# Down products with column blocks in the column groups, combines of 32 rows in four row groups, and the last down in pieces of the contraction

## The chip, the cores and the metric

The kernel runs on one core of a Trainium2 chip. The metric is the time of one execution in microseconds (us), as the median of several runs. Times inside an execution come from one profiled execution and count from its start. PE is TensorE (PEld its weight loads), DVE is VectorE, ACT is ScalarE, SP is SyncE, whose queue (SPq) issues nearly all DMA.

## What is computed

One layer of a decoder for 256 tokens of width 2048, in float32: two mixers side by side (HGRN2 and MoBA), a mixture of 32 experts, and a gate by per-layer embeddings. The change touches the experts and what follows them:

```
# hier_moe: each token picks one of 4 groups and 2 of its 8 experts
def expert_block(args):
    xr, e = args                       # rows of the expert's tokens
    return (silu(xr @ w_gate[e]) * (xr @ w_up[e])) @ w_down[e]
y = zeros((N, D)).at[tok_pad].add(yb * w_pad[:, None])
...
x = x + hier_moe(rmsnorm(x, norm_ffn_g), ...)
hp = rmsnorm(x, norm_ple_g)
x = x + sigmoid(hp @ w_ple_gate) * (p @ w_ple_proj)
return rmsnorm(x, norm_final_g)
```

w_gate and w_up are (2048, 512) for each expert, w_down is (512, 2048): 4 MiB each.

## The kernel before

The kernel first streams the dense weights (to about 740 us), then makes one pass for each expert (32 here, pass m = 0 to 31, at most WIN = 32 tokens each), and last the gate of the per-layer embedding, called the gate stage here. Each engine has its own program; they meet in semaphores.

A pass on PE (expert, from L1700): gate products (half_hidden, L1656: 16 products of a 128x32 stationary and 512 columns, four at a time in the four column groups of the array, each group summing four of the 16 parts of the contraction), then the combines of the pass before (L1687), then up products (the same into acc[1]), turning of the combine weights (L1673), the gathering of the next pass's tokens (dispatch, L1641), the folding of the four partial sums with the identity (folded, L1665), and the down products (L1718). The down products of before: for each of four blocks n of 512 output columns, the four parts c of the contraction go to the four column groups, so that the result in `big` (four PSUM banks) is four blocks of 32 rows, one partial sum each. ACT copies blocks 0 and 1 into y_sb (L735), DVE blocks 2 and 3 (L1264). A combine v (block n = v // 2, token half t = v % 2) multiplies sel_T (128 rows: the 32 weights repeated four times) with the 128 rows of y_sb, which also sums the four parts; DVE adds the result into y_t (add, L1272). There are eight combines, into four banks; combines 4 to 7 wait for the adds that empty them.

Weights come by SP: in pass m, when the gate products are done, gate weights of the next pass are asked for (L347, slot_e); after up products the next up (L350, slot_b), after down products the next down (L353, slot_c, in hT_all). Each slot holds 4 MiB and one load.

The last pass (last_expert): combines 0 to 3 of pass 30 stand ahead of its gate products, 4 to 7 behind. Its down weights come in four pieces (L428) by output block: last_down(n), L1746, needs piece n; ACT copies block n (L765), last_combine (L1755) follows for that block, while the next block's down runs. add_last (DVE, L1305) sums into y_t; turn_last(c) (PE, L1432) transposes four 128-column chunks j of y_t once adds 2c and 2c+1 are done. turned_hi (ACT, L542) and turned_lo (DVE, L871) split each chunk into two fp32r parts h_hi and h_lo.

The gate stage: 32 bites of 1024 weight columns per partition, 8 for each of 4 output blocks. hi_ple (ACT, L528) and lo_ple (DVE, L895) split a bite, PE takes 12 products of it (L1438 to L1440), 2.7 us. Bite b < 8 of the first block needs chunks 2b and 2b+1 of h. ACT's queue is written by hand: bite b's conversion, then for b = 4 to 7 two squares of y_t (part_squares, L488), then the root, then a sigmoid (L787) of a finished block. Four banks of bite buffers let ACT be three bites ahead.

## Time and profile before

| | us |
|---|---|
| median of 3 runs | 1760.52 (1759.72 to 1760.55) |
| the profiled execution | 1759.53 |
| its span | 1757.7 |
| PE busy | 1612.5 (92%) |
| DVE busy | 789.2 (45%) |
| ACT busy | 524.9 (30%) |

The page of the profile cuts the span in 40 slices of 43.9 us. Each digit is the busy share in tenths, and the last line is what DMA moved:

```profile
PE   7999999999999999999888888889888889888997
DMA  9443444444455568599999999999999999999851
GB/s 380 171 189 144 150 178 163 180 174 161 175 208 197 191 270 360 222 399 411 433 432 430 431 435 432 432 430 431 433 433 431 432 430 433 433 432 431 369 192 65
```

The passes over the experts are slices 18 to 38. A busy share is an average; which engine sets the time is read from the waits.

### The profile page before, as it was taken

To read this page: it belongs to the slowest core of one execution; us is meant where nothing else is said; L and a number is where in the kernel's file an instruction comes from. 1 tells how busy PE (TensorE), PEld (TensorE's weight loads), DVE (VectorE), ACT (ScalarE), POOL (GpSimd) and SP (SyncE) were. 2 spreads that over 40 slices of the span, in tenths; PEclk is the share of its full clock that TensorE was granted. 3 is DMA by queue.
4 is the path that set the end of the run, shared out by engine and by line. 5 is a ranking of instruction groups with operands and counts; after the bars stand their busy time and mean duration, and the time that the engine had idled before them with its cause. 6 is when DMAs were issued, how large, how long until landed. Compare 5 with 4: busy or idle time off the path is not lost.

```text
span 1757.7 us, 21340 instructions
## 1 busy us (share of the span) xinstructions
PE 1612.5 (92%) x8726; PEld 977.5 (56%) x8726; DVE 789.2 (45%) x1137; ACT 524.9 (30%) x755; POOL 7.6 (0%) x6
## 2 busy tenths in 40 slices
PE   7999999999999999999888888889888889888997
PEld 5888888888888888733332333233333233333486
DVE  5456666565555565454323332333332333233465
ACT  6443434455544344421111101111101110101364
POOL 0000000000010000000000000000000000000000
PEclk9999999999999999999898988999988998899999
DMA  9443444444455568599999999999999999999851
GB/s 380 171 189 144 150 178 163 180 174 161 175 208 197 191 270 360 222 399 411 433 432 430 431 435 432 432 430 431 433 433 431 432 430 433 433 432 431 369 192 65
DMA packets 28274, 559.06 MB, mean 318 GB/s; under 512 B 3265, under 2 KB 3649, under 8 KB 5569
## 3 DMA queue, kind: packets, MB, share of 16 engines
q1 hardware_dynamic: 28080, 558.31, 76.7%
q8 instruction: 37, 0.61, 0.1%
q14 instruction: 13, 0.10, 0.0%
q10 hardware_dynamic: 144, 0.04, 0.0%
HBM read 556.24 MB, written 2.10 MB: 318 GB/s over the span
## 4 chain that ended last, share of the span: by engine, by line
PE 61%; DMA 35%; ACT 1%; DVE 1%; issue 1%; SPq 1%; DVEq 0%; ACTq 0%
DMA arena<-in_w_gate 31%; PE acc L1438 12%; PE acc L1439 12%; PE acc L1440 12%; PE acc L1656 10%; PE big L1687 2%; PE big L1718 2%; PE big L1438 2%; PE big L1440 2%; PE big L1439 2%; PE big L1493 1%; DMA slot_b<-in_w_up 1%; DMA work<-in_masks 1%; DMA hT_all<-in_w_down 1%; PE big L1617 1%
## 5 line engine op out<-in xcount | busy, mean ns | idle before, releaser
L888 DVE TENSOR_TENSOR bite_lo<-ring,bite_hi 128x1024 fp32r<-128x1024 f32 x239 | 293.6, 1245 | 214.3 <-ACT bite_hi L505 213.6
L1438 PE MATMUL acc<-bite_hi,hT_hi 128*128 128x512 f32 x832 | 329.6, 396 | 13.5 <-DVE bite_lo L875 6.6
L505 ACT ACTIVATE bite_hi<-ring 128x1024 fp32r<-128x1024 f32 x239 | 252.3, 1059 | 292.1 <-PE acc L1440 288.4
L1439 PE MATMUL acc<-bite_hi,hT_lo 128*128 128x512 f32 x832 | 325.5, 391 | 0.0
L1440 PE MATMUL acc<-bite_lo,hT_hi 128*128 128x512 f32 x832 | 325.3, 391 | 0.0
L1272 DVE TENSOR_TENSOR ring<-ring,big 128x512 f32<-128x512 f32 x240 | 165.2, 688 | 243.0 <-PE big L1687 243.0
L1656 PE MATMUL acc<-arena,small 128*32 128x512 f32 x1024 | 149.4, 737 | 93.8 <-DMA arena<-in_w_gate 91.5
L1687 PE MATMUL big<-work,small 128*128 128x512 f32 x496 | 221.4, 599 | 0.7 <-ACT work L735 0.7
L1438 PEld LDWEIGHTS acc<-bite_hi,hT_hi 128*128 128x128 f32 x832 | 157.2, 189 | 50.3 <-DVE bite_lo L888 10.3
L1440 PEld LDWEIGHTS acc<-bite_lo,hT_hi 128*128 128x128 f32 x832 | 157.2, 189 | 33.1
L1439 PEld LDWEIGHTS acc<-bite_hi,hT_lo 128*128 128x128 f32 x832 | 157.3, 189 | 31.3
L1687 PEld LDWEIGHTS big<-work,small 128*128 128x128 f32 x496 | 91.6, 190 | 131.3 <-issue 129.5
L1656 PEld LDWEIGHTS acc<-arena,small 128*32 128x32 f32 x1024 | 36.6, 131 | 204.6 <-DMA arena<-in_w_gate 114.4
L1718 PE MATMUL big<-hT_all,small 128*32 128x512 f32 x928 | 129.3, 708 | 17.9 <-DVE small L1258 11.4
L1656 PE MATMUL acc<-slot_b,small 128*32 128x512 f32 x992 | 114.6, 603 | 2.6 <-DMA slot_b<-in_w_up 2.6
L718 ACT ACTIVATE small<-acc 128x512 f32<-128x512 f32 x32 | 19.2, 600 | 314.9 <-PE acc L1656 314.9
L1264 DVE COPY work<-big 128x512 f32<-128x512 f32 x62 | 39.9, 686 | 147.2 <-PE big L1718 147.2
L735 ACT ACTIVATE work<-big 128x512 f32<-128x512 f32 x62 | 33.7, 594 | 186.4 <-PE big L1718 186.4
L1718 PEld LDWEIGHTS big<-hT_all,small 128*32 128x32 f32 x928 | 33.0, 126 | 91.0 <-issue 91.0
L713 ACT ACTIVATE small<-acc 128x512 f32<-128x512 f32 x32 | 19.1, 597 | 214.1 <-PE acc L1656 214.1
L1656 PEld LDWEIGHTS acc<-slot_b,small 128*32 128x32 f32 x992 | 29.7, 110 | 82.8 <-issue 79.4
L1220 DVE TENSOR_TENSOR small<-acc,lrn 128x512 f32<-128x512 f32 x32 | 22.1, 692 | 90.1 <-PE acc L1649 90.1
(298 smaller groups left out, 1425.8 us busy)
## 6 DMA issues: line engine op xcount, KB each, us to landing
arena<-in_w_gate SPq DMA_DIRECT2D x31, 4096.0 KB, 23.2
ring<-in_halves SPq DMA_DIRECT2D x60, 2048.0 KB, 7.7
slot_b<-in_w_up SPq DMA_DIRECT2D x30, 4096.0 KB, 22.6
hT_all<-in_w_down SPq DMA_DIRECT2D x29, 4096.0 KB, 22.8
arena<-in_halves SPq DMA_DIRECT2D x6, 2048.0 KB, 8.0
xtok<-in_x SPq DMA_DIRECT2D x4, 1024.0 KB, 12.6
arena<-in_w_up SPq DMA_DIRECT2D x1, 4096.0 KB, 17.4
slot_a<-in_w_down SPq DMA_DIRECT2D x1, 4096.0 KB, 13.4
```

The lines of the kernel that those rows point to most:

```text
L505: nc.scalar.activation(bite_hi[:, BITE * buf:BITE * (buf + 1)], src, ACT.Copy).then_inc(hi_ready, 1)
L735: nc.scalar.activation(y_sb[:, 512 * k:512 * (k + 1)], big[:, 512 * k:512 * (k + 1)], ACT.Copy).then_inc(s["rows_act"], 1)
L888: tt(bite_lo[:, at], ring[g // PER_HALF % RING][:, quarter:quarter + BITE], bite_hi[:, at].bitcast(F32), ALU.subtract).then_inc(lo_ready, 1)
L1220: tt(win.rearrange("p (n b) s -> p b n s", n=4), acc[0][:, :].rearrange("p (b n s) -> p b n s", b=4, n=4), learnt("g_ffn").rearrange("p (n ...
L1264: nc.vector.tensor_copy(y_sb[:, 512 * k:512 * (k + 1)], big[:, 512 * k:512 * (k + 1)])\
L1272: tt(ys, x_t[v % 2][:, w] if first else ys, big[:, 512 * (v % 4):512 * (v % 4 + 1)], ALU.add)\
L1438: mm(dst, x_hi, y_hi, start=start, stop=False)
L1439: mm(dst, x_lo, y_hi, start=False, stop=False)
L1440: return mm(dst, x_hi, y_lo, start=False, stop=stop)
L1656: ins = mm(bank[rows, :], win[:, k, :], w[:, FE * k:FE * (k + 1)], start=k < TILES, stop=k >= DC - TILES)
L1687: mm(big[:, 512 * (v % 4):512 * (v % 4 + 1)], sel_T[:, t, :], y_sb[:, 512 * n:512 * (n + 1)], start=True, stop=True).then_inc(s["filled"], 1)
L1718: ins = mm(big[rows, 512 * n:512 * (n + 1)], hid[:, c, :], w_d[:, D * n + 512 * c:D * n + 512 * (c + 1)], start=True, stop=True)
```

## The change

- Down products: the loop over the contraction part c is outside, the output block n inside. Block n goes to column group n, and the four parts c are summed in PSUM, all in one bank, acc[1]. The result is 32 rows of block n in rows 32n to 32n+31, complete.
- rows_out: one copy of ACT, 512 columns wide, into y_sb (now 512 columns). DVE copies nothing.
- Combines: v is now (n = v % 4, t = v // 4), with the 32 rows of block n of sel_T and y_sb, so row group n of the array. Combines 4 to 7 write the banks of 0 to 3 and wait for their adds.
- last_expert: all eight combines of pass 30 stand behind the gate products.
- The last down: four pieces by contraction part, then one copy, last_combine 0, 2, 4, 1, 3, 5, then turn_last(0). turn_last(1) comes between the token halves of bite 1, turn_last(2) and last_combine 6 and 7 behind bite 2, turn_last(3) behind bite 4.
- ACT: turned_hi of chunks 0 to 3 after bite 0, of 4 to 11 after bite 3, of 12 to 15 after bite 5's conversion. DVE's order of adds, turned_lo and lo_ple follows.
- The first 2 MiB of the gate stage come as one bite of 512 KiB and the rest.
- The host lays w_down out by contraction part (`rows(w_exp_down, FC)`), the same bytes per partition and load.

```diff
             return big[:, 512 * (v % 4):512 * (v % 4 + 1)]
+        LAST_ORDER = (0, 2, 4, 1, 3, 5, 6, 7)
+
         def last_bank(v):
-            if v < 2:
-                return acc[v][:, :]
-            return mid[:, 512 * (v - 2):512 * (v - 1)] if v < 4 else big[:, 512 * (v - 4):512 * (v - 3)]
+            n, t = v // 2, v % 2
+            if n == 1:
+                return acc[t][:, :]
+            return big[:, 1024 + 512 * t:1536 + 512 * t] if n else mid[:, 512 * t:512 * (t + 1)]
         def turned_at(n, j):
             bank = j // 2 % 2
             at = 256 * (j % 2)
-            return acc[bank][:, at:at + 256] if j // 4 % 2 == 0 else mid[:, 512 * bank + at:512 * bank + at + 256]
+            return mid[:, 512 * bank + at:512 * bank + at + 256] if j // 4 % 2 == 0 else acc[bank][:, at:at + 256]
         def x_bank(t):
...
             def load_ple(i):
                 if i >= RING:
                     sp.wait_ge(lo_ready, DENSE + PER_HALF * (i - RING + 1))
+                if i == 0:
+                    sp.dma_start(ple_ring[0][:, 0:BITE], halves[DENSE_HALVES][:, 0:BITE]).then_inc(ple_first_in, 16)
+                    sp.dma_start(ple_ring[0][:, BITE:HALF], halves[DENSE_HALVES][:, BITE:HALF]).then_inc(ple_in[0], 16)
+                    return
                 sp.dma_start(ple_ring[i % RING], halves[DENSE_HALVES + i]).then_inc(ple_in[i % RING], 16)
             for i in range(RING):
...
             def hi_ple(b):
                 half, at = b // PER_HALF, BITE * (b % PER_HALF)
-                if b % PER_HALF == 0:
+                if b == 0:
+                    act.wait_ge(ple_first_in, 16)
+                elif b == 1 or b % PER_HALF == 0:
                     act.wait_ge(ple_in[half % RING], landed(half))
                 if b < LAST:
                     act.wait_ge(bite_used, DENSE + b - BUFS + 1)
...
             def rows_out(m):
                 act.wait_ge(down_done, m + 1)
-                for k in range(2):
-                    nc.scalar.activation(y_sb[:, 512 * k:512 * (k + 1)], big[:, 512 * k:512 * (k + 1)],
-                                         ACT.Copy).then_inc(s["rows_act"], 1)
+                nc.scalar.activation(y_sb, acc[1][:, :], ACT.Copy).then_inc(s["rows_act"], 1)
             def expert(m):
...
             up_out(last)
             turned_weights(last)
             silu(last)
-            for n in range(4):
-
-                act.wait_ge(piece_done, n + 1)
-                nc.scalar.activation(y_sb[:, 512 * n:512 * (n + 1)], big[:, 512 * n:512 * (n + 1)],
-                                     ACT.Copy).then_inc(s["rows_act"], 1)
+            rows_out(last)
             act.wait_ge(up_done, last + 1)
             act.wait_ge(gate_done, last + 1)
-            for c in range(2):
-                hi_ple(c)
-                turned_hi(2, learnt("g_ple"), (4 * c, 4 * c + 4))
-            hi_ple(2)
-            hi_ple(3)
-            turned_hi(2, learnt("g_ple"), (8, DC))
+            hi_ple(0)
+            turned_hi(2, learnt("g_ple"), (0, 4))
+            for b in range(1, 4):
+                hi_ple(b)
+            turned_hi(2, learnt("g_ple"), (4, 12))
             def gate(v):
...
             for b in range(LAG + 1, N_PLE * IN_BITES + LAG):
                 if b < N_PLE * IN_BITES:
                     hi_ple(b)
+                if b == LAG + 2:
+                    turned_hi(2, learnt("g_ple"), (12, DC))
                 if b < AT_ROOT:
                     for v in (2 * (b - LAG - 1), 2 * (b - LAG) - 1):
                         act.wait_ge(s["added"], last * 8 + (COUNTED + v + 1))
...
                 dve.wait_ge(s["silu_done"], m + 1)
                 tt(hid, silu_v, up_T, ALU.mult).then_inc(s["hid_ready"], 1)
-            def rows_out(m):
-
-                dve.wait_ge(down_done, m + 1)
-                for k in range(2, 4):
-                    nc.vector.tensor_copy(y_sb[:, 512 * k:512 * (k + 1)], big[:, 512 * k:512 * (k + 1)])\
-                        .then_inc(s["rows_dve"], 1)
-
             def add(m, v, first=False):
                 dve.wait_ge(s["filled"], m * 8 + (COUNTED + v + 1))
-                w = slice(512 * (v // 2), 512 * (v // 2 + 1))
-                ys = y_t[v % 2][:, w]
-                tt(ys, x_t[v % 2][:, w] if first else ys, big[:, 512 * (v % 4):512 * (v % 4 + 1)], ALU.add)\
+                w = slice(512 * (v % 4), 512 * (v % 4 + 1))
+                ys = y_t[v // 4][:, w]
+                tt(ys, x_t[v // 4][:, w] if first else ys, big[:, w], ALU.add)\
                     .then_inc(s["added"], 1)
             def expert(m, first=False, begin=False):
...
             def add_last(v):
-                dve.wait_ge(s["filled"], last * 8 + (COUNTED + v + 1))
+                dve.wait_ge(s["filled"], last * 8 + (COUNTED + LAST_ORDER.index(v) + 1))
                 ys = y_t[v % 2][:, 512 * (v // 2):512 * (v // 2 + 1)]
                 tt(ys, ys, last_bank(v), ALU.add).then_inc(s["added"], 1)
...
                 tt(times_g[:, at:at + 512], ys, g_fin[:, 512 * n:512 * (n + 1)], ALU.mult).then_inc(s["times_g_ready"], 1)
             g_ple = learnt("g_ple")
-            for v in range(4):
-                add_last(v)
-            turned_lo(2, g_ple, (0, 2))
-            for v in range(4, 6):
-                add_last(v)
+            add_last(0)
+            add_last(1)
             lo_ple(0)
-            turned_lo(2, g_ple, (2, 4))
-            for v in range(6, 8):
-                add_last(v)
-            turned_lo(2, g_ple, (4, 6))
+            turned_lo(2, g_ple, (0, 4))
             lo_ple(1)
-            turned_lo(2, g_ple, (6, 8))
+            add_last(2)
+            add_last(3)
             lo_ple(2)
+            add_last(4)
+            add_last(5)
+            turned_lo(2, g_ple, (4, 8))
             lo_ple(3)
-            turned_lo(2, g_ple, (8, DC))
+            turned_lo(2, g_ple, (8, 12))
+            add_last(6)
+            add_last(7)
             for b in range(LAG + 1, N_PLE * IN_BITES + LAG):
                 if b < N_PLE * IN_BITES:
                     lo_ple(b)
+                if b == LAG + 2:
+                    turned_lo(2, g_ple, (12, DC))
                 if b == AT_ROOT:
                     mean_squares(2)
                     factors(2)
...
             def combine(m, v):
+                n, t = v % 4, v // 4
                 if v == 0:
                     pe.wait_ge(s["selT_out"], m + 1)
-                if v < 2:
-                    pe.wait_ge(s["rows_act"], m * 2 + (ROWS_FROM + v + 1))
-                elif v < 4:
-                    pe.wait_ge(s["rows_dve"], m * 2 + (ROWS_FROM + v - 1))
-                if v >= 4:
+                    pe.wait_ge(s["rows_act"], m + (ROWS_FROM + 1))
+                if t:
                     pe.wait_ge(s["added"], m * 8 + (COUNTED + v - 3))
-                n, t = v // 2, v % 2
-                mm(big[:, 512 * (v % 4):512 * (v % 4 + 1)], sel_T[:, t, :], y_sb[:, 512 * n:512 * (n + 1)],
+                rows = slice(WIN * n, WIN * (n + 1))
+                mm(big[:, 512 * n:512 * (n + 1)], sel_T[rows, t, :], y_sb[rows, :],
                    start=True, stop=True).then_inc(s["filled"], 1)
+
+            def down(w_d, c):
+
+                for n in range(TILES):
+                    rows = slice(WIN * n, WIN * (n + 1))
+                    ins = mm(acc[1][rows, :], hid[:, c, :], w_d[:, D * c + 512 * n:D * c + 512 * (n + 1)],
+                             start=c == 0, stop=c == FC - 1)
+                return ins
             def expert(m, slots, landed_at, begin=False):
...
                 folded(1)
                 pe.wait_ge(down_in, landed_at[2])
                 pe.wait_ge(s["hid_ready"], m + 1)
-                if not begin:
-                    pe.wait_ge(s["added"], m * 8 + (COUNTED + -8))
-                for n in range(4):
-                    for c in range(FC):
-                        rows = slice(WIN * c, WIN * (c + 1))
-                        ins = mm(big[rows, 512 * n:512 * (n + 1)], hid[:, c, :],
-                                 w_d[:, D * n + 512 * c:D * n + 512 * (c + 1)], start=True, stop=True)
+                for c in range(FC):
+                    ins = down(w_d, c)
                 ins.then_inc(down_done, 1)
             def last_expert(last):
-                for v in range(4):
-                    combine(last + (-1), v)
                 pe.wait_ge(s["win_ready"], last + 1)
                 pe.wait_ge(e_in, last * 16)
                 half_hidden(acc[0], slot_e).then_inc(gate_done, 1)
-                for v in range(4, 8):
+                for v in range(8):
                     combine(last + (-1), v)
                 pe.wait_ge(b_in, last * 16)
                 pe.wait_ge(s["hid_ready"], last)
...
                 folded(1)
                 pe.wait_ge(s["hid_ready"], last + 1)
-            def last_down(n):
-
-                pe.wait_ge(piece_in[n], 16)
-                for c in range(FC):
-                    ins = mm(big[WIN * c:WIN * (c + 1), 512 * n:512 * (n + 1)], hid[:, c, :],
-                             slot_c[:, D * n + 512 * c:D * n + 512 * (c + 1)], start=True, stop=True)
-                ins.then_inc(piece_done, 1)
-
             def last_combine(last, v):
-                pe.wait_ge(s["rows_act"], last * 2 + (ROWS_FROM + v // 2 + 1))
-                if v >= 4:
-                    pe.wait_ge(s["rows_act"], last * 2 + (ROWS_FROM + v - 3))
-                mm(last_bank(v), sel_T[:, v % 2, :], y_sb[:, 512 * (v // 2):512 * (v // 2 + 1)],
-                   start=True, stop=True).then_inc(s["filled"], 1)
+                n, t = v // 2, v % 2
+                if v == 0:
+                    pe.wait_ge(s["rows_act"], last + (ROWS_FROM + 1))
+                if n == 3:
+                    pe.wait_ge(s["added"], last * 8 + (COUNTED + 5 + t))
+                rows = slice(WIN * n, WIN * (n + 1))
+                mm(last_bank(v), sel_T[rows, t, :], y_sb[rows, :], start=True, stop=True).then_inc(s["filled"], 1)
             dispatch(0)
             turn_window(0)
...
             with pe.Fori(2, PROJECT_AT) as m:
                 expert(m, steady, (m * 16, m * 16, m * 16))
-            pe.wait_ge(s["rows_act"], 2 * PROJECT_AT + ROWS_FROM)
-            pe.wait_ge(s["rows_dve"], 2 * PROJECT_AT + ROWS_FROM)
+            pe.wait_ge(s["rows_act"], PROJECT_AT + ROWS_FROM)
             with pe.Fori(PROJECT_AT, last) as m:
                 expert(m, steady, (m * 16, m * 16, m * 16))
             last_expert(last)
-            last_down(0)
-            last_down(1)
-            last_combine(last, 0)
-            last_combine(last, 1)
-            last_down(2)
-            last_combine(last, 2)
-            last_combine(last, 3)
-            last_down(3)
+            for c in range(FC):
+                pe.wait_ge(piece_in[c], 16)
+                ins = down(slot_c, c)
+            ins.then_inc(down_done, 1)
+            for v in LAST_ORDER[:6]:
+                last_combine(last, v)
             turn_last(0, last)
-            last_combine(last, 4)
-            last_combine(last, 5)
-            turn_last(1, last)
-            last_combine(last, 6)
-            last_combine(last, 7)
+
             def ple_products(b, t):
                 i, k2 = b // IN_BITES, 2 * (b % IN_BITES)
...
                 pe.wait_ge(lo_ready, DENSE + b + 1)
                 for t in range(TT):
                     ple_products(b, t)
-                if b < 2:
-                    turn_last(b + 2, last)
+                    if b == 1 and t == 0:
+                        turn_last(1, last)
+                if b == 2:
+                    turn_last(2, last)
+                    last_combine(last, 6)
+                    last_combine(last, 7)
+                if b == 4:
+                    turn_last(3, last)
             for t in range(TT):
                 for b in range((N_PLE - 1) * IN_BITES, N_PLE * IN_BITES):
                     if t == 0:
...
-    by_column = a(w_exp_down[0]).reshape(EXPERTS, FC, P, 4, 512).transpose(0, 2, 3, 1, 4).reshape(EXPERTS, P, -1)
-                  w_down=by_column, g_final=a(norm_final_g).reshape(1, D))
+                  w_down=rows(w_exp_down, FC), g_final=a(norm_final_g).reshape(1, D))
```

## Rows read from the trace of the kernel before

**Rows 1.** The chain of work that ended last: shares of the span by engine.

```profile
PE 61%; DMA 35%; ACT 1%; DVE 1%; issue 1%; SPq 1%; DVEq 0%; ACTq 0%
```

**Rows 2.** Windows: us, busy PE, PEld, DVE, ACT, POOL; clock, DMA share, GB/s.

```profile
1200.00:1300.00 100.00, 89.46 (x560) 34.47 (x556) 34.55 (x65) 12.63 (x26) 0.00 (x0) 0.94 1.01 433
```

**Rows 3.** Timeline of PE in a pass: start, duration, operation, count [idle before].

```profile
1247.22 5.34 PE L1656 MATMUL acc<-arena,small 128*32 128x512 f32 x32 [3.83 <-DMA arena<-in_w_gate]
1252.49 7.13 PE L1687 MATMUL big<-work,small 128*128 128x512 f32 x16
1259.56 3.64 PE L1656 MATMUL acc<-slot_b,small 128*32 128x512 f32 x32
...
1268.28 3.64 PE L1718 MATMUL big<-hT_all,small 128*32 128x512 f32 x32 [0.57 <-DVE small L1258]
1276.35 6.25 PE L1656 MATMUL acc<-arena,small 128*32 128x512 f32 x32 [4.43 <-DMA arena<-in_w_gate]
```

**Rows 4.** Timeline of PE behind the projection of pass 16.

```profile
1197.60 3.64 PE L1656 MATMUL acc<-arena,small 128*32 128x512 f32 x32 [1.45 <-ACT proj_all L689]
```

**Rows 5.** Timeline of SP's queue: the issues of down(2) and gate(3).

```profile
783.76 0.33 SPq L353 DMA_DIRECT2D hT_all<-in_w_down  x1
795.92 0.35 SPq L347 DMA_DIRECT2D arena<-in_w_gate  x1
```

**Rows 6.** DMA issues of those two: size, us from issue to landing.

```profile
hT_all<-in_w_down SPq DMA_DIRECT2D x1, 4096.0 KB, 14.8
...
arena<-in_w_gate SPq DMA_DIRECT2D x1, 4096.0 KB, 13.5
```

**Rows 7.** Windows, in the first passes.

```profile
790.00:800.00 10.00, 10.00 (x66) 3.83 (x59) 4.99 (x11) 1.68 (x3) 0.00 (x0) 1.00 0.93 372
```

**Rows 8.** Timeline of PE from the last gate products to the gate stage.

```profile
1626.02 3.64 PE L1656 MATMUL acc<-arena,small 128*32 128x512 f32 x32 [1.57 <-DMA arena<-in_w_gate]
...
1635.89 5.34 PE L1656 MATMUL acc<-slot_b,small 128*32 128x512 f32 x32 [2.60 <-DMA slot_b<-in_w_up]
...
1644.73 1.92 PE L1746 MATMUL big<-hT_all,small 128*32 128x512 f32 x16 [0.47 <-DVE small L1258]
1646.59 1.98 PE L1755 MATMUL acc<-work,small 128*128 128x512 f32 x4
...
1658.20 0.47 PE L1438 MATMUL big<-bite_hi,h_hi 128*128 128x512 f32 x1 [0.39 <-DVE ple_lo L895]
...
1661.04 1.03 PE L1432 MATMUL acc<-cst,ring 128*128 128x128 f32 x8
```

**Rows 9.** Timeline of ACT in the last pass and the gate stage.

```profile
1645.86 0.60 ACT L765 ACTIVATE work<-big 128x512 f32<-128x512 f32 x1 [2.18 <-PE big L1746]
...
1653.98 1.56 ACT L542 ACTIVATE h_hi<-acc,lrn 128x256 fp32r<-128x256 f32 x4
...
1661.68 1.57 ACT L542 ACTIVATE h_hi<-acc,lrn 128x256 fp32r<-128x256 f32 x4 [1.83 <-PE acc L1432]
...
1666.98 1.08 ACT L528 ACTIVATE bite_hi<-arena 128x1024 fp32r<-128x1024 f32 x1
...
1669.16 1.07 ACT L528 ACTIVATE bite_hi<-arena 128x1024 fp32r<-128x1024 f32 x1
...
1748.74 0.69 ACT L787 ACTIVATE ring<-big,stat 128x512 f32<-128x512 f32 x1 [5.85 <-PE big L1440]
```

**Rows 10.** Timeline of DVE in the same stretch.

```profile
1647.75 0.69 DVE L1305 TENSOR_TENSOR ring<-ring,acc 128x512 f32<-128x512 f32 x1 [3.07 <-PE acc L1755]
...
1654.85 0.88 DVE L871 SCALAR_TENSOR_TENSOR h_lo<-acc,lrn,h_hi 128x256 fp32r<-128x256 f32 x2 [2.64 <-ACT h_hi L542]
1655.64 1.28 DVE L1305 TENSOR_TENSOR ring<-ring,big 128x512 f32<-128x512 f32 x2
1656.84 1.22 DVE L895 TENSOR_TENSOR ple_lo<-arena,bite_hi 128x1024 fp32r<-128x1024 f32 x1
...
1686.88 1.22 DVE L895 TENSOR_TENSOR ple_lo<-ring,bite_hi 128x1024 fp32r<-128x1024 f32 x1
```

10 lines of the change are left out of this document (4 added, 6 removed).

## The prediction

> **What bounds the kernel now.** I read the chain of work that ended last first: PE holds 61% of it and loads 35% [rows 1]; the loads are those of the experts' weights, in the passes over the experts from about 750 to 1645 us. The windows of 100 us then show what limits those passes: DMA is busy the whole time at 433 GB/s while PE is busy 89% of it [rows 2]. A pass needs three loads of 4.19 MB, so 9.7 us each and 29.1 us together. The timeline of PE in one pass gives the same period from gate to gate (1247.22 to 1276.35) and shows 3.83 and 4.43 us of waiting for the gate weights ahead of it [rows 3]. How deep that cover is shows at pass 16, where the 12 extra products of the projection made PE late: the gate products start at 1197.60 after a wait for ACT and none for DMA [rows 4], and the window around it still moves 433 GB/s [rows 2]. So what a pass costs PE is nothing to the time as long as it stays under 29 us; what counts is the stretch before the loads have become the bound, the last pass, and the stage of the gate of the per-layer embedding behind it.
>
> **The change, part by part.** *The passes.* Down products stay 16 of one shape (3.64 us) and gain sums in PSUM, as the gate products of the same shape have them now at 3.64 us: nothing. The eight combines cost PE 7.13 us [rows 3], 0.88 each. No row has products of 32 contraction rows in four row groups. The nearest are those in four column groups: 16 in 3.64 us, 0.23 each against 0.88, so four in 0.91. Upper bound: no overlap, 0.88 each. I take the nearest, 0.91. The fifth combine then waits for the first add, since it writes the same bank. Add starts 1.16 us after its combine starts (1646.59 to 1647.75) [rows 8, 10], four adds in a row take 0.64 each [rows 10], so the eighth combine may start at 1.16 + 4 x 0.64 = 3.7 and ends at 4.6 us: 2.5 us less for PE, not 5. DVE loses its two copies, ACT one of two. All of it lies in the wait for DMA and gives nothing there.
>
> The Trainium skill (TensorE: Matmul & The Clock Gate, Measured speedup vs the span model) has four row groups at 3.07 times, not 4; four combines would then be an estimated 1.15 us. No row here shows it.
>
> *The first passes.* There PE is ahead of nothing: it issues the loads too late. Gate(3) is asked for at 795.92, when down(2), asked for at 783.76, had 2.6 us to go (it landed 14.8 us after its issue, at 798.6) [rows 5, 6]; gate(3) landed at 809.4, 10.8 us behind it and not 9.7. The window 790 to 800 moves 372 GB/s [rows 7], 1.4 us of traffic short of 433. With combine(0) 2.5 us shorter that issue comes at 793.4, and the next two also earlier. The later loads move up by 1.1 us (bounds: 0, if PE's clock falls there, and 2.6, twice the window's loss, as the windows beside it run a little low too).
>
> *The last pass.* Gate(31) landed at 1626.02 and up(31) at 1635.89 [rows 8]; with 1.1 less these are 1624.9 and 1634.8. Today four of pass 30's combines run ahead of the gate products, in the wait. The change puts all eight behind them. The gate products after waits of 3.8 and 4.4 us took 5.34 and 6.25 us [rows 3], at the lower clock for part; the wait here is about 6 us, so I take 6.1: end 1631.0, combines to 1635.6, and up(31) starts there, 0.3 us earlier than now. Today it takes 5.34 us, after 2.60 us of idling [rows 8]; behind a full stretch of combines it took 3.64 [rows 3]. The wait is gone, so I take 3.64: in all 2.0 us gained (0.3 if the clock stays low).
>
> *From the last hidden layer to the first product of the gate stage.* Now 1644.73 to 1658.20, 13.5 us [rows 8]. New: 16 down products, ACT's read 3.7 us after their start (a group of four was read 1.13 us after its start, 1644.73 to 1645.86, and three more groups come at some 0.86 each [rows 8, 9]), combine 0.73 behind (1645.86 to 1646.59), v=0, 2, 4 together and v=1 0.9 later, its add 1.16 behind and 0.69 long, transposes 0.1 later, their first copy 0.64 behind (1661.04 to 1661.68), h_lo 0.87 behind that (1653.98 to 1654.85) and as long, product 0.14 later (DVE's end at 1658.06 to 1658.20) [rows 8 to 10]. That is 9.8 us, 3.7 less. The pieces by contraction don't bind: the last lands 9.7 us behind up(31), at 1644.5, and is wanted at 1642.7 + 2.7 = 1645.4. The first bite of the stage lands 1.2 us later and is ready in time; today the whole 2 MB half comes 4.9 us after the last piece, at 1650.5, before ACT's queue comes to it just ahead of its copies at 1653.98: the split of that load costs and gives nothing.
>
> *Inside the gate stage*, which runs to ACT's last sigmoid at 1748.74 [rows 9], PE gets work that today stands ahead of it: one more turn of four chunks (1.03 us, the row of 1661.04) and combines 6 and 7, which share a row group, 0.88 each and 0.2 to refill: +3.0 us. And a new wait: turned_hi(12 to 16) stands in ACT's queue ahead of four squares and the conversion of bite 6, but can't start before turn_last(3), behind bite 4. Counted from the end of bite 4: copy 0.64, four copies 1.43, a pair of squares 1.22 (a bite and a pair are 2.18 [rows 9]), conversion 0.95 + 0.2, ple_lo 1.15 (1.22 busy [rows 10]), 0.14: 5.7 us. PE has the turn and bite 5, 0.9 + 2.75 = 3.7: it stands 2.0 us. Smaller ones: 0.1 at bite 2 and 0.2 at bite 4, where DVE comes with h_lo and ple_lo behind the adds. At bite 11 DVE's ple_lo ends behind two gated blocks at 1688.1 [rows 10] with 2.3 us in hand; the stage's root and sigmoids now start some 3 us later against PE, 0.6 short. Together +2.9, so the stage grows by 5.9.
>
> Sum: -2.0 - 3.7 + 5.9 = **+0.2 us** on the profiled execution's 1759.53 us (span 1757.7 and 1.8 around it), which lies 1.0 under the median of the three runs; so 1760.7 against 1760.52. A measurement of this kernel tells about 0.2%, 3.5 us, from no change.
>
> **The rivals.** *The low clock stays in up(31)*: the combines in front are shorter and have gaps; for it, PE idles for about 1 us among those combines, and after idling it ran low; against it, that every up behind combines ran at 3.64. +1.7: 1762.4. *Slower: row groups don't overlap.* Each combine then takes 0.88 as now. Place: pass 30's combines, 7.1 behind a gate that also lands 1.1 later, so up(31) starts at 1639.2 and not 1635.6; and v=1, fourth in line, 1.75 later. It decides as soon as the four take over 1 us more than 0.91. +0.2 + 3.6 + 1.75: 1766.1.
>
> The Trainium skill (TensorEngine Tiling, Key Properties) says that a change of the tiling mode drains TensorE, which would make the combines cost more still. The trace has such a change at 1252.49, gate products to combines, with no gap to see [rows 3]; an estimate from that row is no cost.
>
> *Faster: more comes out of the loads and less goes to ACT.* The first passes give 2.6 instead of 1.1 and the 2 us wait at bite 6 mostly fails to appear, as ACT has the copies done sooner: 1757.2, or a little below. For it, the low windows beside 790 to 800; against it, ACT's order is fixed. *PE becomes the bound of the passes*, because more idling lowers its clock: with all three groups of 16 at the lower level (7.3 us each), combines at 5.5 and the 5.1 us of small work between up and down, a pass would take 32 us, 3 us a pass too long; it decides from 29.1 on; against it, after each gate the clock was back for the combines [rows 3].
>
> **Chances.** Forecast 0.42, low clock in up(31) 0.22, no overlap 0.10, PE the bound 0.03, faster by loads and no wait 0.23, of which half reaches 0.2%. Faster by over 0.2% 0.15, within 0.67, slower 0.18. The range goes from the faster rival's 1757.0 to 1765.0, over the low clock and half way into no overlap.
>
> **What would show it.** In the profile after: combines of a pass end 4.6 us after they start; gate to gate still 29.1 us and the wait for DMA 6 us or more; gate(3) asked for 2.5 us earlier; up(31) at 3.64 us; first product of the gate stage near 1652; a wait of PE of 2 us at bite 6; the stage from first product to last sigmoid near 96 us. Wrong, if a pass takes over 29.2 us, if four combines take over 2 us, or if PE doesn't wait at bite 6.

## The result and the profile after

The changed kernel takes 1763.98 us (median of 12, 1760.38 to 1768.82) against 1760.88 for the kernel before beside it (12, 1759.72 to 1763.08): +3.1 us, ratio 1.0021 with an interval of 1.0012 to 1.0030. The forecast was 1760.7, in a range from 1757.0 to 1765.0. The loss is small, but its interval excludes a ratio of 1. A second series, told with experiments 5 and 6, has 1.0010 (1.0001 to 1.0019).

The profiled execution of the changed kernel took 1768.82 us, span 1766.3; it is the longest of the twelve, 4.8 us over their median. From the page of the kernel after (chain of work that ended last):

```profile
PE 58%; DMA 36%; ACT 2%; DVE 1%; issue 1%; SPq 1%; ACTq 0%; DVEq 0%
```

PE holds 58% of the chain and DMA 36% [rows 1 have 61 and 35]. Windows of the kernel after, in the columns of [rows 2]:

```profile
770.00:842.00 72.00, 66.79 (x462) 24.23 (x454) 22.29 (x48) 9.42 (x19) 0.00 (x0) 0.88 0.97 407
1200.00:1300.00 100.00, 80.16 (x560) 29.09 (x552) 28.14 (x58) 11.16 (x23) 0.00 (x0) 0.90 1.01 434
1647.00:1653.00 6.00, 5.53 (x37) 1.69 (x36) 0.29 (x1) 0.00 (x0) 0.00 (x0) 0.72 1.04 434
1657.00:1663.00 6.00, 4.60 (x18) 3.59 (x17) 5.50 (x9) 4.40 (x7) 0.00 (x0) 0.72 1.00 423
```

At 1200 to 1300 the loads are as before, 434 GB/s against 433 [rows 2], with PE busy 80 of 100 us where it was 89. The first passes (770 to 842) move 407 GB/s. In the kernel before the same window has a higher clock, 0.98, and 416 GB/s:

```profile
770.00:842.00 72.00, 70.43 (x478) 27.86 (x472) 29.60 (x61) 11.07 (x23) 0.00 (x0) 0.98 0.99 416
```

The last two rows of the kernel after are new to it: a PE clock of 0.72 across the last down products and again across the first products of the gate stage.

PE in the first passes, in a later one and at the end, from its timeline (start, length, group, and the wait ahead of it):

```profile
755.32 7.07 PE L1653 MATMUL acc<-arena,small 128*32 128x512 f32 x64 [0.85 <-DVE small L1223]
...
770.83 3.64 PE L1653 MATMUL acc<-slot_b,small 128*32 128x512 f32 x32
774.41 1.14 PE L1682 MATMUL big<-work,small 32*128 32x512 f32 x8
776.38 3.63 PE L1682 MATMUL big<-work,small 32*128 32x512 f32 x8 [0.83 <-DVE ring L1268]
779.94 6.26 PE L1653 MATMUL acc<-hT_all,small 128*32 128x512 f32 x32
...
803.48 6.44 PE L1653 MATMUL acc<-slot_b,small 128*32 128x512 f32 x32
...
1251.00 6.25 PE L1653 MATMUL acc<-arena,small 128*32 128x512 f32 x32 [6.07 <-DMA arena<-in_w_gate]
1257.18 1.14 PE L1682 MATMUL big<-work,small 32*128 32x512 f32 x8
1259.09 2.92 PE L1682 MATMUL big<-work,small 32*128 32x512 f32 x8 [0.76 <-DVE ring L1268]
1261.93 3.64 PE L1653 MATMUL acc<-slot_b,small 128*32 128x512 f32 x32
...
1629.92 6.23 PE L1653 MATMUL acc<-arena,small 128*32 128x512 f32 x32 [5.05 <-DMA arena<-in_w_gate]
1637.98 2.91 PE L1682 MATMUL big<-work,small 32*128 32x512 f32 x8 [0.76 <-DVE ring L1268]
1640.83 3.64 PE L1653 MATMUL acc<-slot_b,small 128*32 128x512 f32 x32
...
1647.98 5.34 PE L1689 MATMUL acc<-hT_all,small 128*32 128x512 f32 x32 [0.47 <-DVE small L1261]
...
1659.29 0.79 PE L1435 MATMUL big<-bite_hi,h_hi 128*128 128x512 f32 x1 [1.40 <-DVE h_lo L875]
1659.88 0.63 PE L1436 MATMUL big<-bite_hi,h_lo 128*128 128x512 f32 x1
...
1684.58 0.47 PE L1435 MATMUL big<-bite_hi,h_hi 128*128 128x512 f32 x1 [2.00 <-DVE ple_lo L899]
...
1698.68 0.50 PE L1435 MATMUL big<-bite_hi,h_hi 128*128 128x512 f32 x1 [0.26 <-DVE ple_lo L899]
```

Four combines in row groups (x8) take 1.14 us together, the next four 2.91, and the last ends 4.83 us after the first starts. Behind the last pass's up products, at full clock (3.64), the down products take 5.34: part of them ran at the lower of TensorE's two levels. The first products of the gate stage take 0.63 where they took 0.39. From PE's timeline of the kernel before, its first gate products, up products of the first passes, and a first product of the gate stage:

```profile
753.91 7.07 PE L1656 MATMUL acc<-arena,small 128*32 128x512 f32 x64 [0.85 <-DVE small L1220]
...
780.06 3.64 PE L1656 MATMUL acc<-hT_all,small 128*32 128x512 f32 x32
...
1658.50 0.39 PE L1439 MATMUL big<-bite_hi,h_lo 128*128 128x512 f32 x1
```

The wait of 2.00 us at bite 6 (1684.58) is there, and one of 0.26 at bite 11.

ACT at bite 6, and its last sigmoid:

```profile
1679.44 1.57 ACT L551 ACTIVATE h_hi<-acc,lrn 128x256 fp32r<-128x256 f32 x4 [3.84 <-PE acc L1429]
...
1682.11 1.06 ACT L537 ACTIVATE bite_hi<-arena 128x1024 fp32r<-128x1024 f32 x1
...
1757.28 0.69 ACT L789 ACTIVATE ring<-big,stat 128x512 f32<-128x512 f32 x1 [5.85 <-PE big L1437]
```

The four copies (L551) wait for PE's transposes, and the conversion of bite 6 (L537) stands behind them: that is the forecast chain. From first product to last sigmoid the stage takes 1757.28 - 1659.29 = 97.99 us; before it was 90.54.

Some of PE's waits (total, times, longest), after (L1653, L1682) and before (L1656):

```profile
PE acc L1653 <- DMA arena<-in_w_gate: 145.7, 27, 6.1
PE big L1682 <- DVE ring L1268: 23.6, 31, 0.8
PE acc L1656 <- DMA arena<-in_w_gate: 91.5, 25, 6.0
```

The wait for gate weights, which takes up what the passes save, has grown to 145.7 us; in the changed kernel it is up to 6.1 us a pass.

The first passes went otherwise than forecast. The queue's issues of down(2) and gate(3), in the columns of [rows 5]:

```profile
786.27 0.33 SPq L356 DMA_DIRECT2D hT_all<-in_w_down  x1
798.47 0.35 SPq L350 DMA_DIRECT2D arena<-in_w_gate  x1
```

In PE's rows above, gate products at 770.83 take 3.64 us. The up products behind the combines, which took 3.64 before, take 6.26 (779.94) and 6.44 (803.48). Gate(3) is asked for at 798.47: 43.15 us after the first gate products, which start at 755.32. Before it was 795.92 - 753.91 = 42.01. So it came 1.1 us later, not 2.5 earlier.

Budget of the two profiled executions, after less before, in us:

| stretch | before | after | difference | forecast |
|---|---|---|---|---|
| to the first gate products | 753.91 | 755.32 | +1.4 | 0 |
| from there to the products of gate(31), which start as it lands | 872.11 | 874.60 | +2.5 | -1.1 |
| from there to the end of up(31) | 15.2 | 14.55 | -0.65 | -0.9 |
| last hidden layer to first product of the gate stage | 13.47 | 11.31 | -2.2 | -3.7 |
| first product to last sigmoid | 90.54 | 97.99 | +7.45 | +5.9 |
| sum | | | +8.5 (span +8.6) | +0.2 |

The first row belongs to no part of the change: it arises in the dense stage, where the granted clock from 30 to 45 us was 0.77 and before 0.89, around a wait of PE for DVE of 4.9 us that was 4.1 before. In the other traces of both kinds of pass this start lies anywhere between 753.65 and 756.68. The second profiled execution of the changed kernel (1766.19 us) has +1.5, -0.2, -0.7, -2.2 and +7.45 in these rows, with gate(3) asked for at 41.46 and gate(31) landed at 871.89. So the +2.5 of the loads is not in every execution of the changed kernel.

A part of the loss lies outside this budget. The time of an execution is longer than its span, by 2.5 to 2.6 us in all 12 executions of the changed kernel and by 1.8 to 1.9 in every execution of the kernel before whose span is on record. With the new passes alone (3) it is 2.2 on average, with the new tail alone (4) 2.0. So 0.7 of the 3.1 us is outside the span; the forecast kept the 1.8. What makes it up stays open.

Over the twelve executions the time goes with PE's granted clock: the one with the highest mean clock (0.937) took 1760.38 us, and the one with the lowest (0.928) took 1768.75. The correlation over the twelve is -0.91. That doesn't say which brings the other: gate products behind long waits for loads also run low [rows 3].

### The profile page after: what moved, and what is told of

The parts are those of the page before. It is cut to its first block, busy times and chain, and to the rows that moved or that the text cites. A ratio compares the mean times of both kernels' runs of the same rounds, so it can differ in the third digit from the quotient of the medians.

```text
span 1766.3 us, 21179 instructions
## 1 busy us (share of the span) xinstructions
PE 1541.3 (87%) x8726; PEld 936.6 (53%) x8726; DVE 732.4 (41%) x1074; ACT 507.8 (29%) x721; POOL 7.6 (0%) x6
## 4 chain that ended last, share of the span: by engine, by line
PE 58%; DMA 36%; ACT 2%; DVE 1%; issue 1%; SPq 1%; ACTq 0%; DVEq 0%
DMA arena<-in_w_gate 34%; PE acc L1435 12%; PE acc L1437 12%; PE acc L1436 12%; PE acc L1653 11%; PE big L1490 1%; DMA hT_all<-in_w_down 1%; PE acc L1689 1%; PE big L1435 1%; DMA work<-in_masks 1%; PE big L1437 1%; PE big L1436 1%; PE big L1682 1%; PE big L1614 1%; PE mid L1638 1%
## 5 line engine op out<-in xcount | busy, mean ns | idle before, releaser
L1268 DVE TENSOR_TENSOR ring<-ring,big 128x512 f32<-128x512 f32 x240 | 146.2, 681 | 427.2 <-PE big L1682 427.2
L1653 PE MATMUL acc<-arena,small 128*32 128x512 f32 x1024 | 172.1, 834 | 148.1 <-DMA arena<-in_w_gate 145.7
L1653 PEld LDWEIGHTS acc<-arena,small 128*32 128x32 f32 x1024 | 39.5, 147 | 278.4 <-DMA arena<-in_w_gate 170.3
L1682 PE MATMUL big<-work,small 32*128 32x512 f32 x496 | 127.9, 644 | 23.6 <-DVE ring L1268 23.6
L1653 PE MATMUL acc<-slot_b,small 128*32 128x512 f32 x992 | 134.5, 691 | 0.8 <-DMA slot_b<-in_w_up 0.8
L1689 PE MATMUL acc<-hT_all,small 128*32 128x512 f32 x960 | 110.9, 602 | 17.1 <-DVE small L1261 9.4
L1682 PEld LDWEIGHTS big<-work,small 32*128 32x128 f32 x496 | 45.9, 182 | 104.8 <-DVE ring L1268 77.7
L1653 PEld LDWEIGHTS acc<-slot_b,small 128*32 128x32 f32 x992 | 33.3, 124 | 98.7 <-issue 86.6
L1689 PEld LDWEIGHTS acc<-hT_all,small 128*32 128x32 f32 x960 | 32.3, 110 | 71.8 <-issue 58.6
L743 ACT ACTIVATE work<-acc 128x512 f32<-128x512 f32 x32 | 19.1, 597 | 167.9 <-PE acc L1689 167.9
L1638 PE MATMUL mid<-xtok,small 128*32 128x512 f32 x512 | 61.6, 598 | 0.4 <-DVE small L1171 0.4
```

Of the source, the lines that this page charges most:

```text
L1268: tt(ys, x_t[v // 4][:, w] if first else ys, big[:, w], ALU.add)\
L1638: ins = mm(mid[WIN * q:WIN * (q + 1), 512:1024], sel[:, t, :], x_t[t][:, 512 * q:512 * (q + 1)], start=t == 0, stop=t == 1)
L1653: ins = mm(bank[rows, :], win[:, k, :], w[:, FE * k:FE * (k + 1)], start=k < TILES, stop=k >= DC - TILES)
L1682: mm(big[:, 512 * n:512 * (n + 1)], sel_T[rows, t, :], y_sb[rows, :], start=True, stop=True).then_inc(s["filled"], 1)
L1689: ins = mm(acc[1][rows, :], hid[:, c, :], w_d[:, D * c + 512 * n:D * c + 512 * (n + 1)], start=c == 0, stop=c == FC - 1)
```

## The experiments

**Theory.** The sum is right at full clock, and what is over comes from PE's clock. The thinned passes leave PE idle, and products behind them run low: in the last down and the first bites (1.7 + 1.45 us), and in up products of the first passes, where they delay loads. **Rivals.** The new tail as such is dearer than worked out, or the wait at bite 6 is worth more than its 2 us; or loads scatter alone.

**1. The wait at bite 6 taken out.** The last turn of four chunks moves from behind bite 4 to behind bite 3; nothing else.

```diff
-                if b == 4:
+                if b == 3:
                     turn_last(3, last)
```

> The changed kernel with one edit: turn_last(3) behind bite 3 and not behind bite 4. Theory (the 2.0 us wait of PE at bite 6 comes from ACT's queue, where turned_hi of chunks 12 to 15 waits for turn_last(3) ahead of four squares and bite 6's conversion): turned_hi finds its chunks ready, the wait at bite 6 goes, and the stage from first product to last sigmoid shrinks by 2.0 to 2.3 us against the changed kernel's. Rival (ACT and DVE are short of time in this stretch anyway, so the wait moves): a wait of 1 to 2 us at bite 5, 6 or 7 remains and the stage stays within 0.5 us of the changed kernel's.

1760.29 us against 1761.01 before (0.9997, 0.9988 to 1.0006). No wait is left at bite 6, and the stage takes 95.24 instead of 97.99. PE's timeline:

```profile
1642.56 5.34 PE L1689 MATMUL acc<-hT_all,small 128*32 128x512 f32 x32 [0.47 <-DVE small L1261]
...
1653.87 0.80 PE L1435 MATMUL big<-bite_hi,h_hi 128*128 128x512 f32 x1 [1.40 <-DVE h_lo L875]
```

Theory borne out: last down and first products are as slow as in the changed kernel, so the 2.75 us between the two stages are something else: 2.00 of the wait, 0.26 of that at bite 11, which is gone too, and 0.5 not traced. The wait costs what it lasts, and its removal brings level with before, not below it. The stage is still 4.7 us longer than before. By the two measurements of the changed kernel (1.0021, and 1.0010 below) this edit is worth 2.3 to 4.2 us.

**2. The clock held up by work that nobody needs.** Two spare products of 128x128 by 128x512, into a bank that the down products start anew, stand between the fourth and fifth combine of every pass but the last.

```diff
+            def filler(n):
+
+                for _ in range(n):
+                    mm(acc[1][:, :], ident, x_t[0][:, 0:512], start=True, stop=True)
...
                         combine(m + (-1), v)
+                        if v == 3:
+                            filler(2)
```

> The changed kernel plus two spare products (128x128 stationary, 512 columns, into acc[1], which nobody reads) between combines 3 and 4 of every pass: 1.75 us of work in a wait of 0.8. Theory (in the first passes, where PE sets the pace, the thinner combines let PE's clock fall, and the up products behind them run low, 6.3, 6.4 and 4.9 us instead of 3.64): with the spare products the clock stays up, combines take 5.7 us and up 3.64, so gate(3) is asked for 2 to 2.4 us earlier than in the changed kernel, counted from the first gate products, and up(31) lands about as much earlier; time 2 us under the changed kernel's. Rival (it is the narrow products, 32 rows, that lower the clock, or chance): up still runs at 5 us or more, and the time is that of the changed kernel or 1 us over it.

1762.47 us against 1761.01 (1.0012, 1.0003 to 1.0021).

```profile
772.91 1.14 PE L1687 MATMUL big<-work,small 32*128 32x512 f32 x8
773.98 1.98 PE L1676 MATMUL acc<-xtok,cst 128*128 128x512 f32 x4
775.89 1.90 PE L1687 MATMUL big<-work,small 32*128 32x512 f32 x8
777.72 3.64 PE L1653 MATMUL acc<-hT_all,small 128*32 128x512 f32 x32
...
1643.13 3.64 PE L1694 MATMUL acc<-hT_all,small 128*32 128x512 f32 x32 [0.47 <-DVE small L1261]
...
1652.75 0.50 PE L1435 MATMUL big<-bite_hi,h_hi 128*128 128x512 f32 x1 [1.40 <-DVE h_lo L875]
...
1653.32 0.39 PE L1437 MATMUL big<-ple_lo,h_hi 128*128 128x512 f32 x1
```

The spare products fill the wait for the adds: from the first combine to the up products it is 4.81 us, against 4.75 in the changed kernel's later passes at full clock (1257.18 to 1261.93) and 5.53 in this pass. The up products behind them take 3.64 instead of 6.26. Gate(3) is asked for at 39.81 us after the first gate products instead of 43.15 (41.46 in the changed kernel's second profile). Gate(31) lands at 871.15 instead of 874.60 (871.89). Last down (3.64) and first product (0.50, then 0.39) are at full clock too; the stretch is 9.62 (forecast 9.8) and the stage 96.53 (forecast 96.4). So at full clock the forecast's sums for the end hold to 0.2 us. The profiled execution took 1760.84, but the median is 1.6 over it: the last pass has no spare products here, and only the profiled execution is known to have run it at full clock. Up products and issue came as the theory had them, and in no pass of this trace do the up products take over 4 us; in the changed kernel 13 and 12 of 31 groups do. The 2 us that it gave the time are not shown: 1.0012 lies between the changed kernel's 1.0010 and 1.0021.

**3 and 4. The change in two halves.** One kernel has the new passes with the whole tail of before, the other the old passes (down products over four banks, combines of 128 rows) with the new tail.

```diff
-            rows_out(last)
+            for n in range(4):
+
+                act.wait_ge(piece_done, n + 1)
...
-            hi_ple(0)
-            turned_hi(2, learnt("g_ple"), (0, 4))
...
+            for c in range(2):
+                hi_ple(c)
+                turned_hi(2, learnt("g_ple"), (4 * c, 4 * c + 4))
```

> The passes as changed (down products summed in PSUM, one copy, combines in four row groups), everything from the last pass's down products on as in the kernel before, and pass 30's combines split about the gate products as before. If the passes' part costs through the clock in the first passes (theory): up(31) lands 1 to 2.5 us later than in the kernel before counted from the first gate products, and the time is 1 to 2.5 us over it. If the whole loss is in the gate stage (rival): within 0.5 us of the kernel before, or up to 1.1 us under it.

```diff
-                for c in range(FC):
-                    ins = down(w_d, c)
+                for n in range(4):
+                    for c in range(FC):
...
-                mm(big[:, 512 * n:512 * (n + 1)], sel_T[rows, t, :], y_sb[rows, :],
+                n, t = v // 2, v % 2
+                mm(big[:, 512 * (v % 4):512 * (v % 4 + 1)], sel_T[:, t, :], y_sb[:, 512 * n:512 * (n + 1)],
```

> The passes as in the kernel before, the tail as changed (last down by contraction, combines of the last pass in row groups, the new order in the gate stage). My sum: 3.7 us less from the last hidden layer to the first product, 5.9 more in the stage: 2.2 us over the kernel before, 3.7 if the first products of the stage run at the low clock. Rival (the tail is neutral and the loss is all in the passes): within 0.5 us of the kernel before.

New passes alone: 1760.04 us against 1761.01 (0.9997, 0.9988 to 1.0006), so the theory's loss of 1 to 2.5 us in the passes did not come, and the rival's figure holds. New tail alone: 1762.75 (1.0012, 1.0002 to 1.0022), +1.7 where the terms gave +2.2. PE with the new tail alone:

```profile
1638.57 3.64 PE L1665 MATMUL acc<-slot_b,small 128*32 128x512 f32 x32 [2.45 <-DMA slot_b<-in_w_up]
...
1645.72 3.87 PE L1703 MATMUL acc<-hT_all,small 128*32 128x512 f32 x32 [0.47 <-DVE small L1265]
...
1655.56 0.50 PE L1447 MATMUL big<-bite_hi,h_hi 128*128 128x512 f32 x1 [1.40 <-DVE h_lo L878]
...
1679.37 0.47 PE L1447 MATMUL big<-bite_hi,h_hi 128*128 128x512 f32 x1 [2.01 <-DVE ple_lo L902]
```

Down 3.87, first product 0.50, wait 2.01: the stretch is 9.84 and the stage 96.52, so the tail behind old passes runs at full clock and costs what was worked out. Its gate products of the last pass are followed by a wait of 2.45 us for up(31), and still the clock holds. In its profile gate(31) lands at 874.26, 2.15 later than before, while gate(3) is asked for at 42.01 as before: the loads come later here for a reason that the first issues don't show. All four traces of old passes (before, 4, 6 and 10) ask for gate(3) at 42.0 and have gate(31) at 872.11, 874.26, 872.39 and 873.29, so the landing scatters by 2.15 us at equal first issues. The new passes alone, in their profile, ask for gate(3) at 41.46 and have gate(31) at 871.52, 0.6 earlier than before.

**5 and 6. All eight last combines together.** Each goes to a bank of its own, so that combines 6 and 7 no longer split bite 2 from bite 3, and the last turn moves behind bite 3 as in 1; the banks of combines and turns and DVE's order follow. It was run on the new passes and on the old ones.

```diff
-        LAST_ORDER = (0, 2, 4, 1, 3, 5, 6, 7)
+        LAST_ORDER = (0, 2, 4, 6, 1, 3, 5, 7)
...
-                if n == 3:
-                    pe.wait_ge(s["added"], last * 8 + (COUNTED + 5 + t))
...
-            for v in LAST_ORDER[:6]:
+            for v in LAST_ORDER:
                 last_combine(last, v)
...
-                    last_combine(last, 6)
-                    last_combine(last, 7)
-                if b == 4:
+                if b == 3:
                     turn_last(3, last)
```

> The changed kernel with the eight combines of the last pass together ahead of the gate stage, each in a PSUM bank of its own (output block 0 in the first two banks of big, 3 in mid), the first turns in banks of big, adds 6 and 7 ahead of turned_lo of chunks 8 to 11, and turn_last(3) behind bite 3. Theory (the gate stage is longer by exactly the work moved into it and the wait it causes): the stage is 90.5 + one turn (1.0) + 0.4, about 92 us at full clock, the stretch before it stays at 9.6 to 9.9 us, and the time is 3 to 4.5 us under the changed kernel's, 1 to 3 us under the kernel before. Rival (DVE and ACT set the pace of the first bites, whatever PE is given): stage 94 us or more, time like e1_turn_early's.

> The passes of the kernel before (combines of 128 rows, split about the gate products of the last pass) with the tail of e5_all_combines. Theory: 3.7 us less ahead of the stage, 1.4 more in it, nothing else: 2.3 us under the kernel before, with less scatter than kernels with the new passes. If the new passes are worth the 1.1 us that my sum gives them in the first loads, it is 1 us over e5_all_combines; if their cost in clock eats that, level with it or under it.

> The changed kernel unchanged, on the same chip as the next three. If the difference to e1_turn_early was the edit alone (about 2.8 us by the stage at one clock), it lands 2.5 to 3 us over that kernel's 1760.3, at 1763; if a part of the 3.7 us between them was chance of PE's clock, nearer 1762. In its profile the sum of the stage and the stretch before it tells by how much the low clock was in it: 9.6 and 96.5 us without, 11.3 and 98.0 with.

In one series with before at 1761.69: changed kernel again 1763.80 (1.0010, 1.0001 to 1.0019), all combines together 1759.49 (0.9993, 0.9984 to 1.0003), the same on old passes 1759.87 (0.9989, 0.9980 to 0.9998). The changed kernel's second profile had the last hidden layer to the first product in 11.31 and the stage in 97.99, as the first. The stage takes 93.99 on new passes, with the low clock at its start, and 92.62 on old ones without. So combines 6 and 7 between the bites and the late turn cost the change about 4 us, of which the turn has 2.75 in the traces (1). The new passes gained nothing that these intervals show beside the old ones.

**7. With spare products.** To 5 come the spare products of 2 in every pass, the last among them, and five more in the wait for gate(31).

```diff
+                pe.wait_ge(s["rows_act"], last + ROWS_FROM)
+                filler(5)
                 pe.wait_ge(s["win_ready"], last + 1)
```

> e5_all_combines plus spare products (128x128, 512 columns, into acc[1]): two between combines 3 and 4 of every pass, the last one too, and five in the wait for gate(31). Theory (the low clock in the last pass and in the first bites is what is left to gain): gate(31) takes 3.64 and not 6.2 us, up(31) starts when it lands, 0.5 to 1 us earlier, last down and first bites at full clock: 1 to 2 us under e5_all_combines. Rival (where PE's clock falls is a matter of chance in both): level with e5_all_combines within 0.5 us.

> e7_all_combines_filler once more, for its interval and for the question whether its clock holds up by chance. Theory: with the spare products in every pass, gate(3) is again asked for 39.8 us after the first gate products, gate(31) lands 870.7 to 871.2 us after them, last down and first bites run at full clock, and the time is 0.996 to 0.998 of the kernel before. Rival (chance): gate(3) later than 41 us or a last down of 5.3 us, and a ratio nearer 0.9986, as e9 had.

1756.21 us against 1761.69 and, in another series, 1756.59 against 1761.87: both times 0.9970 (0.9958 to 0.9982). It beats the kernel before by 5.3 to 5.5 us, and the changed kernel of the first series by 7.6. Under 5 it is 3.3 us, more than the 1 to 2 expected. PE, and the window of the first passes:

```profile
1619.72 4.56 PE L1684 MATMUL acc<-xtok,cst 128*128 128x512 f32 x10 [0.72 <-ACT work L751]
1625.08 3.64 PE L1661 MATMUL acc<-arena,small 128*32 128x512 f32 x32 [0.80 <-DMA arena<-in_w_gate]
...
1634.79 3.64 PE L1661 MATMUL acc<-slot_b,small 128*32 128x512 f32 x32 [1.32 <-DMA slot_b<-in_w_up]
...
1641.94 3.86 PE L1702 MATMUL acc<-hT_all,small 128*32 128x512 f32 x32 [0.47 <-DVE small L1269]
...
1651.78 0.50 PE L1443 MATMUL big<-bite_hi,h_hi 128*128 128x512 f32 x1 [1.40 <-DVE h_lo L883]
```

```profile
770.00:842.00 72.00, 65.15 (x486) 24.46 (x481) 22.41 (x48) 9.42 (x19) 0.00 (x0) 0.95 1.00 430
```

The spare products fill the wait for gate(31), whose products then take 3.64 instead of 6.23. But up(31) then waits 1.32 us for its own load, so of those 2.6 us half is kept: landing of gate(31) to end of up(31) is 13.35 and not 14.55. In the first passes the loads move 430 GB/s; the same window of the changed kernel above has 407. In the second series' profile, however:

```profile
1642.40 6.37 PE L1702 MATMUL acc<-hT_all,small 128*32 128x512 f32 x32 [0.47 <-DVE small L1269]
```

With the same spare products the last down took 6.37 us, stretch 12.36 and stage 94.22; that execution (1760.54) is the longest of its six. Gate(3) was again at 39.82 and gate(31) landed at 870.65, as the theory of the repeat had them; its last down at full clock did not come. So the spare products held the clock in the first passes in all three traces that have them (39.81, 39.81, 39.82), but not surely in the last down. Without them two of seven traces of new passes had 39.8.

**8 to 10. Spare products in the last pass alone,** on the changed kernel and on 5 (as in 7), and on 6 (two, behind the combines, which stand on both sides of the gate products there).

```diff
                 for v in range(4, 8):
                     combine(last + (-1), v)
+                filler(2)
```

> The changed kernel plus spare products in the last pass alone: five (128x128, 512 columns, into acc[1]) in the wait for gate(31), two between combines 3 and 4 of pass 30. Theory (the loss beyond my sum is the low clock in the last down and in the first bites, 1.7 + 1.45 us, plus 0.5 to 0.8 on up(31)): both run at full clock, the stretch before the stage is 9.6 to 9.9 us and the stage 96.5, the time 3 to 4 us under the changed kernel's, level with the kernel before. Rival (the clock of the passes before decides it): last down still 5.3 us, the time within 1 us of the changed kernel's.

> e7_all_combines_filler without the spare products in the passes, that is e5_all_combines with those of the last pass alone. If the gain of 3.3 us of e7 over e5 is the last pass's clock: within 1 us of e7, 0.997 of the kernel before. If the spare products of the passes give a part of it through the first loads: 1 to 2 us over e7.

> e6_old_passes_all_combines plus two spare products behind combine 7 in the last pass, in the 2.5 us wait for up(31). Theory (it is the idling ahead of up(31) that puts it at the low clock): up(31) takes 3.64 and not 5.34 us, the rest as in e6: 1.7 us under it, 0.998 of the kernel before. Rival (the low clock then falls on the last down or the first bites): level with e6.

Against 1760.33 before: changed kernel with them 1762.89 (1.0011, 1.0000 to 1.0021), all combines with them 1758.31 (0.9986, 0.9977 to 0.9995), on old passes 1759.37 (0.9995, 0.9987 to 1.0004). PE of the first of these:

```profile
1645.84 3.89 PE L1694 MATMUL acc<-hT_all,small 128*32 128x512 f32 x32 [0.47 <-DVE small L1261]
...
1655.70 0.50 PE L1435 MATMUL big<-bite_hi,h_hi 128*128 128x512 f32 x1 [1.40 <-DVE h_lo L875]
```

Its profile did what the theory asked at the end: down 3.89, first product 0.50, stretch 9.86, stage 96.55. But the time is 2.6 us over before. In its first passes up products took 5.84 and 6.02 us, gate(3) came at 42.95 and gate(31) at 874.78, +2.7 in the loads, which is most of what this execution is over before (its span by 3.5). The expectation, which put the whole +3.1 on the last down and the first bites, is missed. Of the 2.6 us, 0.7 are outside the span. The second lies between 5 and 7; that leaves about 3 us, where 1 to 2 were expected, for the spare products of the earlier passes (0.9986 to 0.9970), though the intervals overlap. Its profile (1763.42, the longest of eleven) has a low last down like 7's second one: 12.54. The third has up(31) at 3.64 in its profile, as the spare products are meant to bring, and gained nothing to be measured over 6, as its rival had it. Its theory, that idling ahead of up(31) puts it at the low clock, has 4 against it: there up(31) took 3.64 behind a wait of 2.45 us. None of the three shows a gain from spare products in the last pass alone that is clear of the intervals.

## Why the prediction was right or wrong

The time came 3.3 us over the forecast, within the range, between the two slower rivals (1762.4 and 1766.1), though by neither's mechanism as it was placed. The forecast was a time that can't be told from before (+0.2 us); the measured one is longer by 3.1 us, with a ratio (1.0021) at the edge of the 0.2% that the chances used and an interval from +0.12% to +0.30%. That the time stayed in the range is in part luck: its upper end, 1765.0, was drawn for a low clock in up(31) and for combines that don't overlap, and neither came.

**What bounds the passes: right.** 433 GB/s before and 434 after, and the PE time saved went into the wait for gate weights, 91.5 us in 25 waits before and 145.7 in 27 after. The part of the change that touches 30 passes gives 0.9997 alone (3), which is no measurable change.

**Combines: mechanism right, size to 0.2 us.** Four in row groups took 1.14 us, against 0.91 taken and 4 x 0.88 as the bound; the eight take 4.8, against 4.6. The adds gate the rest: 31 waits for them, 23.6 us, 0.76 or 0.83 each in the rows shown. The rival of no overlap is out. The Trainium skill (TensorE: Matmul & The Clock Gate, Measured speedup vs the span model) has 3.07 times for four row groups, an estimated 1.15 us; the trace agrees: 3.52 / 1.14 = 3.1. Of the drain that the Trainium skill names at a change of tiling mode (TensorEngine Tiling, Key Properties) the trace shows nothing: the combines at 1257.18 start where the gate products end (1251.00 + 6.25).

**First passes: wrong.** The step "with combine(0) 2.5 us shorter that issue comes at 793.4 ... the later loads move up by 1.1 us" held only where the clock held. Over the seven traces of new passes without spare products there, gate(3) came at 39.8 (two), 41.5 (three) and 43 us (two), against 42.0 before, as one up product group took 3.64, 4.9 to 5.3 or 5.8 to 6.3 us. Where it held, the issue was 2.2 us earlier and gate(31) landed 1.0 to 1.2 earlier (1.0 to 1.5 with spare products), near the 1.1; at 41.5 it landed 0.2 to 0.7 earlier, and at 43 2.5 and 2.7 later. These differences are against the kernel before's one trace, 872.11, which is the earliest of the four with old passes (mean 873.0). So that the 1.0 to 1.2 meet the 1.1 is in part luck. The bounds named 0 for a fallen clock, and that end was too kind: the fall costs 2.6 us on the up products and 0.7 on the second four combines ahead of them, more than the 2.5 saved, and then gate(3) is asked for later than before. How much of the late landing this makes is open, since new tail on old passes has 2.15 later too.

That it is the new passes that bring the low clock is shown by a count over all passes. Of the 31 or 32 groups of up products behind combines in each trace, 10 to 14 took over 4 us in every one of the seven traces of new passes without spare products there; none or one did in each of the four of old passes, and none or one in each of the three with spare products (2, 7 twice). Which passes they fall on differs from trace to trace: in 1 and 5 the first is at 819.21 and at 821.02, behind the issue of gate(3).

**Last pass: right.** Landing of gate(31) to end of up(31) 14.55, forecast 14.3; gate products 6.23 for 6.1; up(31) 3.64 in every trace of the new passes. So the low clock in up(31), the rival with the most chance of the slower ones, didn't come where it was looked for.

**Last hidden layer to first product: mechanism right, one term mis-sized.** The sum took the 16 down products at full clock. The stretch is 9.62 to 9.86 where down runs at full clock (2, 4, 8), forecast 9.8; 11.31 in the changed kernel in both its profiles, because the down products took 5.34 and not 3.64: 1.7 us. The rival looked for the low clock one step too early; its price of 1.7 us was right.

**Gate stage: sum right at full clock, the low clock missed again.** The stage at full clock is 96.5, forecast 96.4; the wait at bite 6 is 2.00, forecast 2.0, and at bite 11 0.2 to 0.26, forecast 0.6, so the sum is closer than its terms. The first products at the low clock add 1.45: 97.99 in both profiles. So the low clock, which the sum left out here, is 1.7 + 1.45 = 3.1 us in both profiled executions. All four profiles of new passes and new tail without any spare product (the changed kernel twice, 1 and 5) ran low here; with some, three did not (2, 7, 8) and two did (7 again, 9). That it makes the same +3.1 in the median is not shown: experiment 8 took it away in its profile, and its median (1.0011) stayed beside the changed kernel's (1.0021 and 1.0010). Single profiles don't split the median's excess between the end, the first passes and the scatter of the loads.

**Outside the span: missed.** The forecast added "1.8 around it" as before, and it is 2.5: 0.7 us of the 3.1.

Shown: that the new passes put up products at the low clock and that spare products in the passes take it away again, by the count above; the sums for both stretches of the end at full clock, in 2, 4 and 8; the 0.7 us outside the span; that in all three traces with spare products in the passes the up products ahead of gate(3) take 3.64 and the issue comes at 39.8; that clock and time of the twelve executions go together. Argued, not shown: how much of +3.1 us each low stretch has in a median execution. Open: what the 0.7 us outside the span is, why 4's loads were 2.15 us late at equal first issues, and why the spare products held the last down's clock in one profile of 7 and not in the other.

## What to carry to other kernels

Price a change that thins PE's work at both of its clock levels, for the work behind it as well as for itself: here combines shorter by 2.3 us put 2.6 us on the next group when the clock fell. Look for the place where PE's products are on the path behind such a thinned stretch; that is where gain can be given back. Spare products in all passes with seven in the last paid for themselves (7); in the last pass alone they showed no clear gain (8 to 10). When a stage is rebuilt, work that moves past a critical start comes back inside the next stage: of the +5.9 forecast inside, 3.0 are work that stood ahead of it before, and putting all eight combines together (5) got back more than the whole change cost.
